# Hybrid decoder step on eight cores: last slots and tail of the mixing phase in another order, and the pre-norm weights' row spread by TensorE

### Which function is being tuned?

```
h = rmsnorm(x, g_pre)
s5_x, s5_z, rw_p, rw_z, pl_x, pl_z, gate_cols = split(h @ w_in)
y_s5 = s5_mix(s5_x, ...)      # diagonal complex state space
y_rw = rwkv_mix(rw_p, ...)    # RWKV-7: state (64 x 64) per head, 8 heads
y_pl = pool_mix(pl_x, ...)    # trailing-window means
u_b  = (y_b * silu(z_b)) @ w_up_b          for the three branches b
merged = sum over b of sigmoid(gate_b) * u_b
out  = merged @ w_o
x + rmsnorm(out, g_post), and the new states
```

### Which lines change?

Six things are done.

- The row `norm_pre` is transferred as one row of 4 KB (`g_one`), and TensorE multiplies it by a row of ones into two PSUM banks; VectorE copies these to `gpre_row`. `h_hi` and `h_lo` of tile t-2 stand ahead of tile t's square and `xn` from tile 4 on, the first projection pieces come one tile earlier, and GpSimd makes the first `w_low` ahead of its last masks.
- The last two slots of `PLAN` get 24 and 20 parts, and weights of their own (`CLOSING`) that deal nearly all of them behind `o` of tile 7, and behind `norm` of the sample tile.
- `y_rw` times `z` is done in two steps, for the prompt's rows in `y_out` of tile 7 and for the sample's at the end.
- The first half of the output weights comes in four pieces, each as soon as its quarter of the even buffer is free.
- `proj_mm` counts three times, once for each bank.
- In the final norm VectorE multiplies by `gpost` before the root is there, and the last instruction scales and adds.

```diff
@@ phase_start
-                    sp.dma_start(e.gpre_row[:, :], io["norm_pre"].to_broadcast((P, D))).then_inc(e.g_loaded, 16)
+                    sp.dma_start(e.g_one[:, :], io["norm_pre"]).then_inc(e.g_loaded, 16)
...
+            dve.memset(e.one_row[:, :], 1.0).then_inc(eps, 1)
@@ Setup.gpsimd
             for n in range(5):
+                if h0 and n == 3:
+                    ch.wait()
+                    lo(0)
...
         ch.wait()
-        lo(0)
@@ phase_norm, scalar
                 for t, (at, n) in enumerate(tiles):
+                    if t >= 4:
+                        hi(t - 2)
+                    if t in (6, 7):
+                        split(t - 5)
...
+                    if t in (2, 3):
+                        hi(t - 2)
                     if t == 3:
                         split(0)
-                    if t >= 2:
-                        hi(t - 2)
-                    if t in (5, 6):
-                        split(t - 4)
@@ phase_norm, vector
-                dve.wait_ge(g_loaded, 16)
+                for q in range(2):
+                    dve.wait_ge(g_spread, q + 1)
+                    dve.tensor_copy(gpre_row[:, 512 * q:512 * q + 512], ps[2 + q][:, :]).then_inc(g_taken, 1)
+                dve.wait_ge(g_taken, 2)
                 for t, (at, n) in enumerate(tiles):
+                    if t >= 4:
+                        lo(t - 2)
...
-                    if t >= 2:
+                    if t in (2, 3):
                         lo(t - 2)
@@ phase_norm, tensor
+                pe.wait_ge(g_loaded, 16)
+                for q in range(2):
+                    pe.matmul(ps[2 + q][:, :], e.one_row[:, :], e.g_one[:, 512 * q:512 * q + 512], start=True, stop=True).then_inc(g_spread, 1)
...
+                    if t == 1:
+                        pe.wait_ge(g_taken, 2)
@@ tables
-UNITS_AFTER = (0, 0, 0, 0, 1, 3, 5, 7, 12)
+UNITS_AFTER = (0, 0, 0, 1, 3, 5, 7, 8, 12)
+OPENS = {g: (FIRST_OF if g == len(GROUPS) - 2 else LAST_OF)[g - WR] for g in range(WR + 1, len(GROUPS))}
+CLOSING = {N - 1: {'w': 12, 'tw': 16, 's': 16, 'o': 100}, N: {'norm': 1}}
-SAMPLE_SHARE = 20
-LAST_SHARE = 24
+SAMPLE_SHARE = 24
+LAST_SHARE = 20
@@ schedule
-        weights = OPENING if i == -2 else PRODUCTS
+        weights = OPENING if i == -2 else CLOSING.get(i, PRODUCTS)
@@ phase_mix, sync, load_group
+                    if g == len(GROUPS) - 2:
+                        for k in range(4):
+                            sp.wait_ge(ev["own_mm"], FIRST_OF[g - WR] + k + 1)
+                            first = at * W + k * P
+                            sp.dma_start(dst[:, k * D:(k + 1) * D], io["w_o"][first:first + P, :]).then_inc(out_loaded[k], 16)
+                        return
@@ phase_mix, scalar
-                    act.wait_ge(ev["proj_mm"], 1)
+                    act.wait_ge(ev["proj_mm"], bank + 1)
@@ phase_mix, vector, normed_rows
+                    ds = [slice(512 * d, 512 * d + 512) for d in range(2)]
+                    dve.wait_ge(ev["out_sq"], 2 * h + 1)
+                    tt(y_new[h][0:n, ds[0]], out_banks[h][0][0:n, :], gpost[0:n, ds[0]], ALU.mult).then_inc(ev["out_normed"], 1)
                     dve.wait_ge(ev["out_sq"], 2 * h + 2)
                     tt(o_s1[0:n, h:h + 1], o_ss[0:n, 2 * h:2 * h + 1], o_ss[0:n, 2 * h + 1:2 * h + 2], ALU.add).then_inc(ev["out_s1"], 1)
+                    tt(y_new[h][0:n, ds[1]], out_banks[h][1][0:n, :], gpost[0:n, ds[1]], ALU.mult).then_inc(ev["out_normed"], 1)
...
-                    for d in range(2):
-                        ds = slice(512 * d, 512 * d + 512)
-                        stt(out=y_new[h][0:n, ds], in0=out_banks[h][d][0:n, :], scalar=o_rstd[0:n, h:h + 1], in1=gpost[0:n, ds],
-                            op0=ALU.mult, op1=ALU.mult).then_inc(ev["out_normed"], 1)
                     dve.wait_ge(ev["out_normed"], 2 * h + 2)
-                    tt(y_new[h][0:n, :], y_new[h][0:n, :], x_res[h][0:n, :], ALU.add).then_inc(ev["out_summed"], 1)
+                    stt(out=y_new[h][0:n, :], in0=y_new[h][0:n, :], scalar=o_rstd[0:n, h:h + 1], in1=x_res[h][0:n, :],
+                        op0=ALU.mult, op1=ALU.add).then_inc(ev["out_summed"], 1)
@@ phase_mix, vector
                         out_rows(Tile(*args))
+                        if args[0] == FULL:
+                            for b in range(WB):
+                                evacuated(dve, LAST_OF[GROUPS.index(("in", B_RWZ))] - b)
+                            dve.wait_ge(ev["y_out"], 1)
+                            tt(y_rw[:, :, 0:OWN_P], y_rw[:, :, 0:OWN_P], z[:, :, 0:OWN_P], ALU.mult).then_inc(ev["rw_done"], 1)
                 dve.wait_ge(ev["y_out"], 2)
...
-                tt(y_rw, y_rw, z, ALU.mult).then_inc(ev["rw_done"], 1)
+                tt(y_rw[:, :, OWN_P:], y_rw[:, :, OWN_P:], z[:, :, OWN_P:], ALU.mult).then_inc(ev["rw_done"], 1)
@@ phase_mix, tensor, project
-                    if k == KT - 1:
-                        mm.then_inc(ev["proj_mm"], 1)
+                        if k == KT - 1 and m in (2, 5, KT - 1):
+                            mm.then_inc(ev["proj_mm"], 1)
```

29 lines of the change are left out of this document (12 added, 17 removed).

### What did one profiled run look like?

How to read it: one execution, slowest core, us unless ns; L and a number is a source line. 1 busy time by engine, 2 the same in 40 slices (tenths; PEclk the granted TensorE clock), 3 DMA queues, 4 the chain that set the end, 5 groups by cost and what they waited for, 6 DMA issues and landing times.

```text
span 674.8 us, 18372 instructions; the slowest of 8 cores (657.5 to 674.8 us)
## 1 busy us (share of the span) xinstructions
PE 593.1 (88%) x7726; PEld 546.1 (81%) x7726; DVE 407.8 (60%) x890; ACT 257.7 (38%) x557; POOL 292.1 (43%) x409
## 2 busy tenths in 40 slices
PE   2799998999999987599999888999999898898694
PEld 2789997998899987488888777788879787787693
DVE  3838897578697200466767675767668856425213
ACT  4913221121312111736363629273636256223102
POOL 6712499999890001386434343535154833000000
PEclk9999999698989999789999989999999999797787
DMA  8834432143423389941713113220504030303422
GB/s 248 185 91 126 126 64 69 16 101 84 101 52 70 54 181 270 212 136 8 250 38 128 37 38 127 71 94 3 163 2 129 2 128 2 127 2 125 156 85 89
DMA packets 60770, 67.33 MB, mean 100 GB/s; under 512 B 30904, under 2 KB 45112, under 8 KB 60688
## 3 DMA queue, kind: packets, MB, share of 16 engines
q1 hardware_dynamic: 56016, 65.85, 35.6%
q10 hardware_dynamic: 4672, 0.31, 0.5%
HBM read 56.61 MB, written 8.13 MB: 96 GB/s over the span
## 4 chain that ended last, share of the span: by engine, by line
PE 35%; ACT 11%; DVE 9%; issue 4%; POOL 1%; DMA 1%; DVEq 0%; ACTq 0%; POOLq 0%
PE banks L2027 10%; PE banks L2021 8%; PE banks L2017 3%; PE banks L2117 3%; PE banks L2250 3%; ACT L1598 2%; PE banks L2203 2%; DMA raw<-projected 1%; PE banks L2187 1%; PE banks L2093 1%; PE banks L2035 1%; ACT neg_z L1532 1%; ACT L1606 1%; PE banks L2109 1%; POOL ab_levels L1462 1%
## 5 line engine op out<-in xcount | busy, mean ns | idle before, releaser
L341 PE MATMUL proj_ps<-h_hi,w_high 128*128 128x384 f32 (+1 forms) x312 | 106.7, 342 | 0.8 <-PEq L195 0.8
L343 PE MATMUL proj_ps<-h_hi,w_low 128*128 128x384 f32 (+1 forms) x312 | 103.0, 330 | 0.0
L342 PE MATMUL proj_ps<-h_lo,w_high 128*128 128x384 f32 (+1 forms) x312 | 102.8, 330 | 0.0
L1462 POOL TENSOR_TENSOR ab_levels<-ab_t,level_masks 128x512 f32<-128x512 f32 x33 | 48.1, 1484 | 56.3 <-DVE ab_t L1825 51.6
L2021 PE MATMUL banks<-h_ext,own_w_even 128*128 128x136 f32 (+1 forms) x448 | 66.9, 293 | 1.9 <-PEq L2320 1.9
L341 PEld LDWEIGHTS proj_ps<-h_hi,w_high 128*128 128x128 f32 x312 | 61.7, 198 | 1.2 <-ACT proj_out L223 1.1
L2021 PEld LDWEIGHTS banks<-h_ext,own_w_even 128*128 128x128 f32 x448 | 56.9, 191 | 6.3 <-issue 3.2
L342 PEld LDWEIGHTS proj_ps<-h_lo,w_high 128*128 128x128 f32 x312 | 61.6, 198 | 0.0
L343 PEld LDWEIGHTS proj_ps<-h_hi,w_low 128*128 128x128 f32 x312 | 61.3, 197 | 0.0
L2027 PE MATMUL banks<-t_t,x_m 64*64 64x64 f32 x1312 | 54.2, 223 | 5.8 <-ACT x_m L1532 5.4
L1855 DVE TENSOR_TENSOR t_t<-t_t,banks 128x256 f32<-128x256 f32 (+1 forms) x84 | 33.6, 407 | 39.0 <-PE banks L2027 38.4
(11 more groups left out here) (347 smaller groups left out, 1315.7 us busy)
## 6 DMA issues: line engine op xcount, KB each, us to landing
own_w_even<-in_w_in SPq DMA_DIRECT2D x6, 2048.0 KB, 9.9
w_raw<-in_w_in SPq DMA_DIRECT2D x13, 512.0 KB, 5.4
own_w_odd<-in_w_up SPq DMA_DIRECT2D x3, 2048.0 KB, 9.9
projected<-proj_out SPq DMA_DIRECT2D x9, 516.5 KB, 5.7
raw<-projected SPq DMA_DIRECT2D x8, 580.5 KB, 6.5
xt<-in_x_window SPq DMA_DIRECT2D x8, 512.0 KB, 9.2
own_w_even<-in_w_in SPq DMA_DIRECT2D x8, 512.0 KB, 8.0
own_w_odd<-in_w_in SPq DMA_DIRECT2D x2, 2048.0 KB, 8.9
```

Source lines behind the costliest of these rows:

```text
L341: pe.matmul(out, whi, xhi, start=first, stop=False)
L342: pe.matmul(out, whi, xlo, start=False, stop=False)
L343: return pe.matmul(out, wlo, xhi, start=False, stop=last)
L1462: tt(abm[n], ab, e.lv[:, n:n + 1, :].to_broadcast((P, H, C)), ALU.mult).then_inc(ev["abm"], 1)
```

### How long did it take before?

| | us |
|---|---|
| median of 3 runs | 674.15 |
| lowest and highest run | 670.64, 681.02 |
| the profiled execution: its time | 676.54 |
| its span, slowest core (core 1) | 674.8 |
| spans of all cores | 657.5 to 674.8 |

### What did the forecast say?

TensorE, busy 88% of the span, was taken as the bound, so its waits and slow stretches counted. Opening 1.4, last two slots 2.4 and end 1.3 sum to 5.1 us, giving 669.0 against 674.15; range 660 to 677.

### What happened to the run time?

Change in run time: -1.2%.

The changed kernel took 666.78 us (median of 4 runs, 663.37 to 692.18), the kernel before beside it on the same chip 675.75 (4 runs, 670.64 to 681.02). The ratio of the two is 0.988, with a 95% interval of 0.984 to 0.993: some 8 us less, between 5 and 11. The prediction was 669.0, 5.1 less.

The account below looks back on a forecast made before the run.

Parts of the forecast that it names:

- rival (a): Last stage: the clock stays up, 3.4 us more, 8.5 in all, time 665.6; chance 0.16.
- The opening, 1.4: Normalisation stage: spread row and new order cut TensorE's waits before the barrier, 1.4 us gained.
- the early bound: Opening: the 4 KB row usable no sooner than 5.1; with matmuls in half the time the chain gains 4.6.
- Rival (b): Opening: the row lands only at 8.24, -0.7 for 1.4, since the transfer wasn't what held tile 1; 671.1, chance 0.19.
- Carrying it through whole: After the barrier: order unchanged and TensorE waited for, so the opening's 1.4 us reach the end whole.
- The last two slots, 2.4: Products dealt anew, sample tile's root ahead of the last gates: up-projection at 630.8 against 633.19, 2.4 us gained.
- The last stage, 0: From the up-projection on: the clock still falls, first 24 matmuls take 5.78 again, no gain counted.
- the nearest row: Clock stretch 582 to 592: 0.52 with TensorE busy throughout, taken as a fall without a gap.
- The end, 1.3: Behind the output matmuls: earlier copies and `gpost` product, less a table load of 1.28; 1.3 us gained.
- Rival (d): The end: the table load costs twice its row, time 670.3; chance 0.03.
- Rival (c): Tail: clock falls before the flip at 615.9 and stays low through first output half; 14.9 less 5.1, 684.0; chance 0.07.

Follow-up runs that it names:

- the second pair of executions: Kernel before and changed kernel, both without edit, profiled and timed again as controls: 679.8 us and 675.58 us.
- undo_order: Changed kernel with only the opening's old order of halves, pieces and masks back, the row still spread by TensorE: 668.59 us, ratio 0.983.
- before_dense: Kernel before with TensorE products that nothing reads in all waits of the tail: 670.24 us, ratio 0.992.
- fill_load: Changed kernel with the square root's table loaded early and nineteen unread TensorE products in three waits of the tail: 664.28 us, ratio 0.981.
- the filled kernels: Kernel before with twenty unread products ahead of the sample tile's flip and the up-projection (676.66 us), or twelve more ahead of tile 7's flip (670.24 us).
- the first pair: First profiled executions of the kernel before and the changed kernel, no edit; medians 675.75 us and 666.78 us.
- before_again: Kernel before, without edit, a second time as a control: 679.8 us, ratio to before 1.005.

### Why was the prediction right, and where it was wrong?

**The size as a whole.** Forecast 5.1 us; by the second pair of executions, barrier and tail together give 6.6 (1.5 at the barrier, 61.0 less 55.9 in the tail), by whole times 8 with an interval of 5 to 11. The step that missed is the clock, below; the other terms came within half a microsecond, one of them by luck. By whole times alone rival (a) with its 8.5 would look the better forecast; by stages it is the forecast's terms and 1.4 of (a)'s 3.4.

**The opening, 1.4: size right by luck.** Measured 1.37 (43.27 less 41.90). The two matmuls took 3.78, as 2 x 1.87 said, and the first projection piece stands where it was put. But the row was in use at 5.15, the early bound, not at 6.5, and the first `xn` ended at 11.16, not 12.4: with the row 1.35 sooner and the matmuls at the slow pace, the prediction's own chain comes to some 2.7 by an estimate (1.4 and 1.35; its 4.6 was for matmuls in half the time). Core 1 before and core 2 after do lie 2.7 apart at the barrier (44.15 and 41.45); the means do not. Two things go against it. First, the wait of 2.13 ahead of tile 4's transposes, which the piece was to fill, is core 1's: on six of the sixteen cores of the two executions of before it is 2.1 to 3.5, and these leave the barrier at 44.50 on average, but on ten it is 1.30 to 1.34, and these leave at 42.56. Against 41.67, the mean of the changed kernel's two executions, that is 2.8 and 0.9. Second, TensorE has two new waits on every core of the changed kernel, 0.4 to 1.1 for a later `w_low` and 0.7 for the sample tile's `xn` (slowest core):

```profile
28.36 0.42 PE L356 MATMUL proj_ps<-h_hi,w_high 128*128 128x384 f32 x1 [0.70 <-POOL w_low L255]
...
35.52 0.66 PE L323 MATMUL hT<-ident,xn 8*128 8x8 f32 x8 [0.68 <-DVE xn L289]
```

The prediction took off 0.9 there, for copies to `h_ext`; waits for these of 0.41 to 0.43 stand on four of the sixteen cores of before, and none in the changed kernel. Rival (b) falls with its row at 8.24, but what it said of the transfer holds by half: the spread alone moved nothing (undo_order), and became worth something only with the new order.

**Carrying it through whole** is neither shown nor refuted: the stretch between barrier and `bonus` differs by more between two executions of the same kernel (559.0 and 563.8).

**The last two slots, 2.4: size right, for a cause that the prediction did not separate.** Measured 2.4 and 2.0 from `bonus` to the up-projection (25.26 less 22.90, 24.81 less 22.77), with the flip of tile 7 later by 1.4 (1.2 forecast). It was worked out at the pace of before, and at that pace the root ahead of the gates does save it. But before_dense shows that the pace was most of what was lost: at full pace old and new order differ by 0.3. In the old order the sample tile's flip waits for three gates whose products run behind the slow stretch; in the new one TensorE waits for a gate there itself (0.2 to 2.9 us on ten of the sixteen cores of its two executions, 1.7 on all eight of fill_load), and slow products take up part of that wait. That last sentence is read from the rows; no run parts it.

**The last stage, 0: this step failed.** The prediction said "by the nearest row, the stretch that fell without such a gap, the clock still falls, and I count no gain: the first 24 up-projection matmuls take 5.78 again". They took 3.02 on core 2, at full pace on five of eight cores (seven of eight in the second execution), worth 1.4 us in the mean of the cores. By the table, 41 of 56 cores stand at 1.00 there in the seven executions with the new dealing and no idle products, and none of 24 in the three with the old. This is rival (a), which had a chance of 0.16, with 1.4 instead of its 3.4, since `o` of the sample tile stayed slow. The nearest row was misread. The stretch from 582 to 592 has TensorE busy throughout, but it begins just behind a wait; the same core's windows ahead of it, and the row in which it waited:

```profile
574.00:578.00 4.00, 4.00 (x116) 3.72 (x115) 3.90 (x8) 0.28 (x1) 1.66 (x1) 1.00 0.01 4
578.00:582.00 4.00, 2.08 (x28) 1.43 (x26) 1.63 (x3) 1.50 (x4) 0.00 (x0) 0.92 0.61 182
```

```profile
579.78 0.63 PE L2093 MATMUL banks<-ident,pm 128*128 128x128 f32 x4 [1.66 <-DVE rb_t L1850]
```

TensorE was busy for 2.08 of those 4 us, the clock fell in the last 0.6 of them (0.92 is 1 less 0.5 x 0.64 / 4), and what came next was busy and slow. So that row stood for the waits, not against them. The rule of the Trainium skill that the prediction set against it (page "TensorE: Matmul & The Clock Gate", section "What's actually happening": the array's default is half rate and sustained activity releases it) gave rival (a), and the filled kernels agree with it: 1.00 on eight of eight cores where none stood at 1.00 before.

The other 3.1 us of the first pair's 4.5 (27.61 less 24.14 is 3.5, and 23.15 less 22.78, 0.4, goes against the changed kernel) are not counted for the change: they go with the level of 0.81 in one execution of before, which before_again does not have.

**The end, 1.3: 1.7 measured.** The load costs 0.95 (2.3 less 1.3, 1.0, forecast) and the rewritten end gives 2.7 in place of 2.3. The root ended at E+3.65, not E+3.85, because the first copy and the transposes ran further under the last matmuls than the 0.6 us put down for it: the transposes began at 654.29, before E. The last issue came at E+7.83, not E+8.35; most of that lies behind the prompt's product, where the sample rows' two products and reciprocal took 1.3 us and not 1.8. Rival (d) falls: with the load moved out of the way the end is shorter by 0.94, less than the 1.28 of its row. By the Trainium skill (page "ScalarE: Activation LUTs", section "What ACT_TABLE_LOAD costs") a switch costs 2.66 with the drain; the measurement decides, and here it costs under one microsecond of the path.

**Rival (c)**, slower by 9.8, did not come: a low stretch follows the flip of tile 7 on 13 of the 16 cores of the changed kernel's two executions, and ends within 10.5 us, on all of them ahead of the up-projection.

### What carries over to other kernels?

When a stretch shows TensorE busy and slow, look at the microseconds ahead of it before taking it as slow without a cause: here each such stretch that was followed up began behind waits of 0.7 to 3 us, and the price of a wait was its own length plus that of the products that ran at half pace after it. Price a reorder at both paces, since most of what it wins may be pace; products that nothing reads, put into the waits, are a cheap experiment that parts the two, and in this tail they won what the reorder of the products had won, and some on top of it. Where the whole time scatters more than the effect, count stages on every core, and run both kernels twice before a difference of one execution is given to the change.
